# A recurrence dealt out anew over phases and engines in a one-core RWKV-7 and attention trunk

## What was changed

Behind the inv phases TensorE runs the recurrence of tile i - 1 ahead of the merge of tile i, and the filler of an inv phase stays only in k = 2 and k = 17, so a tile has 8 fillers where it had 12. In "out" the products that need u_tok come after those that don't. The bonus products go from k = 2 to k = 10 (their ScalarE copy from k = 3 to 11, the GpSimd product that they read from k = 0 to 8), the norms of kk from k = 2 to 1, and ScalarE's first key copies from k = 2 to 1. Centring is a sum in k = 0 and one operation in k = 1 that multiplies by -1/64 and adds, in place of a sum, a multiplication and a subtraction in k = 0; square, variance, roots and normalization each come one phase later. The scaling by lnx_g and lnx_b goes from VectorE (k = 16) to ScalarE (k = 16). What VectorE still does of the output comes in k = 17 and 18, as before.

```diff
@@ pe_rec @@
         for k in range(SLOTS):
+            states_first = PHASES[k][0] == "inv"
+            if tile_of(i - 1) and states_first:
+                pe_states(pe, i - 1, k)
             if tile_of(i):
                 pe_merge(pe, i, k)
             if tile_of(i + 1) and k == 0:
                 pe_logits(pe, i + 1)
             if tile_of(i) and k in (1, 2):
-                pe_by_token(pe, i, k)
-            if tile_of(i + 1) and k == 2:
+                pe_key_tokens(pe, i, k)
+            if tile_of(i + 1) and k == 1:
                 pe_norms(pe, i + 1)
-            if tile_of(i - 1):
+            if tile_of(i - 1) and not states_first:
                 pe_states(pe, i - 1, k)
+            if tile_of(i) and k == 10:
+                pe_bonus(pe, i)
@@ pe_merge, phase "inv" @@
-                if part == 0:
+                if part == 0 and k in (2, SLOTS - 3):
                     pe_filler(pe, bank)
@@ pe_states, step "out" @@
+                in_y, in_state = claim(pe, ("y", f, n)), claim(pe, ("state", f, n))
+                pe.matmul(ps[:, in_y, 0:P], ra[:, b, R_OF, ts], state_p[:, :, :], start=True, stop=False)
+                for hh in range(2):
+                    pe.matmul(ps[:, in_y, hh * HD:(hh + 1) * HD], score(f, hh, n, "kr"), v_of(f, n, hh), start=False, stop=False)
+                pe.matmul(ps[:, in_state, 0:P], bk_tok[:, b, n, 1, :], v_tok[:, n, f * P:(f + 1) * P], start=True, stop=False)
                 emptied(pe, ("u", f, n))
-                bank = claim(pe, ("state", f, n))
-                pe.matmul(ps[:, bank, 0:P], bk_tok[:, b, n, 0, :], u_tok[:, :, :], start=True, stop=False)
-                mm = pe.matmul(ps[:, bank, 0:P], bk_tok[:, b, n, 1, :], v_tok[:, n, f * P:(f + 1) * P], start=False, stop=True)
+                mm = pe.matmul(ps[:, in_state, 0:P], bk_tok[:, b, n, 0, :], u_tok[:, :, :], start=False, stop=True)
                 fill(mm, ("state", f, n))
-                bank = claim(pe, ("y", f, n))
-                pe.matmul(ps[:, bank, 0:P], ra[:, b, R_OF, ts], state_p[:, :, :], start=True, stop=False)
                 for hh in range(2):
-                    out = ps[:, bank, hh * HD:(hh + 1) * HD]
-                    pe.matmul(out, score(f, hh, n, "kr"), v_of(f, n, hh), start=False, stop=False)
-                    mm = pe.matmul(out, score(f, hh, n, "br"), u_tok[:, hh, :], start=False, stop=hh == 1)
+                    mm = pe.matmul(ps[:, in_y, hh * HD:(hh + 1) * HD], score(f, hh, n, "br"), u_tok[:, hh, :], start=False, stop=hh == 1)
                 fill(mm, ("y", f, n))
@@ act_rec @@
-            if tile_of(i - 2) and k == 1:
+            if tile_of(i) and k in (1, 3):
+                act_key_tokens(act, i, k)
+            if tile_of(i - 2) and k == 2:
                 act.wait_ge(S("y_centred"), i - 1)
                 act.activation(r_t[:, i - 2, :], k_t[:, i - 2, :], ACT.Square).then_inc(S("y_squared"), 1)
-            if tile_of(i) and k in (2, 3):
-                act_by_token(act, i, k)
-            if k == 3:
+            if k == 4:
                 act_roots(act, i + 1, i - 2, chain)
+            if tile_of(i) and k == 11:
+                act_bonus(act, i)
...
+            if tile_of(i - 2) and k == 16:
+                act_scaled(act, i - 2)
@@ act_scaled, new @@
+        act.wait_ge(S("var_made"), f + 1)
+        bank = filled(act, ("y_t", f))
+        read(act.activation(r_t[:, f, :], flat_pair(bank), ACT.Identity, scale=col("lnx_g", f), bias=col("lnx_b", f)), ("y_t", f))
@@ pool_rec, pool_prepare @@
-            if tile_of(i) and k == 0:
+            if tile_of(i) and k == 8:
                 pool.wait_ge(S("k_decayed"), i + 1)
                 pool.tensor_tensor(k_t[:, i, :], r_t[:, i, :], k_t[:, i, :], MUL).then_inc(S("rk_made"), 1)
...
-        if k == 4:
+        if k == 5:
             pool.wait_ge(S("kk_root"), f + 1)
@@ dve_rec @@
                 if k == 0:
+                    dve_sums(dve, i - 2, chain)
+                elif k == 1:
                     dve_centre(dve, i - 2, chain)
-                elif k == 2:
+                elif k == 3:
                     dve_variance(dve, i - 2)
-                elif k == 4:
+                elif k == 5:
                     dve_normed(dve, i - 2)
@@ dve_sums, dve_centre @@
-        chain(dve.tensor_reduce(stats[:, 0, :], groups, AX.X, ADD))
-        chain(dve.tensor_scalar(stats[:, 0, :], stats[:, 0, :], 1.0 / HD, None, MUL))
-        dve.tensor_tensor(groups, groups, stats[:, 0, :].unsqueeze(2).broadcast_to([P, 2 * NT, HD]), SUB).then_inc(S("y_centred"), 1)
+        chain.mark(dve.tensor_reduce(stats[:, 0, :], k_t[:, f, :].rearrange("p (g i) -> p g i", i=HD), AX.X, ADD))
...
+        chain.wait()
+        dve.scalar_tensor_tensor(groups, stats[:, 0, :].unsqueeze(2).broadcast_to([P, 2 * NT, HD]), -1.0 / HD, groups, MUL, ADD) \
+           .then_inc(S("y_centred"), 1)
@@ dve_output @@
         if step == 0:
-            dve.wait_ge(S("var_made"), f + 1)
-            bank = filled(dve, ("y_t", f))
-            read(dve.tensor_scalar(out_f, flat_pair(bank), col("lnx_g", f), col("lnx_b", f), MUL, ADD), ("y_t", f))
-        elif step == 1:
             emptied(dve, ("y_t", f))
```

More of the change, by code:

```diff
@@ L452, in build @@
                 take(("bk_tok", i, 1), 5)
+            if tile_of(i + 1) and k == 1:
+                take(("ss", i + 1), 6, 2)
             if tile_of(i) and k == 2:
                 take(("bk_tok", i, 2), 4)
-                take(("bonus", i), 5)
-            if tile_of(i + 1) and k == 2:
-                take(("ss", i + 1), 6, 2)
             if tile_of(i - 1):
@@ L469, in build @@
                         take((step, i - 1), 5 if step == "s_out" else 7)
+            if tile_of(i) and k == 10:
+                take(("bonus", i), 7)
             if tile_of(i + 1) and k >= FIRST_GRAM:
@@ L1222, in pe_rec, with pe_filler @@
                 pe_output(pe, i - 2, OUTPUT_AT[k])
-    def pe_filler(pe, bank, n=2 * P):
-        pe.matmul(ps[:, bank, 0:n], ident, table[:, 0:n], start=True, stop=True)
+    def pe_filler(pe, bank):
+        pe.matmul(ps[:, bank, 0:2 * P], ident, table[:, 0:2 * P], start=True, stop=True)
     def pe_logits(pe, f):
@@ L1268, in pe_grams, with pe_key_tokens @@
             fill(mm, ("gram", f, hh, u))
-    def pe_by_token(pe, f, k):
+    def pe_key_tokens(pe, f, k):
         for j in ((0, 1) if k == 1 else (2,)):
@@ L1278, in pe_by_token, with pe_bonus @@
             fill(mm, ("bk_tok", f, j))
[L1279 to L1284, removed]
+    def pe_bonus(pe, f):
+        pe.wait_ge(S("rk_made"), f + 1)
+        bank = claim(pe, ("bonus", f))
+        for t in range(NT):
+            mm = pe.matmul(ps[:, bank, 2 * t:2 * t + 2], k_t[:, f, t * P:(t + 1) * P], rk_heads[:, f, :], start=True, stop=True)
+        fill(mm, ("bonus", f))
     PACKED = range(1, len(LEVELS) - 1)
@@ L1482, in act_rec, with act_key_tokens @@
                 act_seeds(act, i + 1)
-    def act_by_token(act, f, k):
-        for j in ((0, 1) if k == 2 else (2,)):
+    def act_key_tokens(act, f, k):
+        for j in ((0, 1) if k == 1 else (2,)):
             bank = filled(act, ("bk_tok", f, j))
@@ L1490, in act_by_token, with act_bonus, act_scaled @@
                                 ps[:, bank, 0:2 * nt * P].rearrange("p (t q n) -> p t q n", t=nt, q=2), ACT.Copy), ("bk_tok", f, j))
[L1491 to L1495, removed]
+    def act_bonus(act, f):
+        bank = filled(act, ("bonus", f))
+        if f >= 3:
+            act.wait_ge(S("sv_made"), f - 2)
+        read(act.activation(bonus[:, f % 3, :, :], ps[:, bank, 0:2 * NT].rearrange("p (t h) -> p t h", h=2), ACT.Copy), ("bonus", f))
+    def act_scaled(act, f):
+        act.wait_ge(S("var_made"), f + 1)
+        bank = filled(act, ("y_t", f))
+        read(act.activation(r_t[:, f, :], flat_pair(bank), ACT.Identity, scale=col("lnx_g", f), bias=col("lnx_b", f)), ("y_t", f))
     def act_sigmoids(act, f):
@@ L1600, in pool_rec @@
                 pool.memset(state_p[:, :, :], 0.0).then_inc(S("state_zeroed"), 1)
-            if tile_of(i) and k == 0:
-                pool.wait_ge(S("k_decayed"), i + 1)
-                pool.tensor_tensor(k_t[:, i, :], r_t[:, i, :], k_t[:, i, :], MUL).then_inc(S("rk_made"), 1)
             if tile_of(i - 1) and k == 6:
@@ L1623, in pool_rec @@
                     .then_inc(S("state_s_made"), 1)
+            if tile_of(i) and k == 8:
+                pool.wait_ge(S("k_decayed"), i + 1)
+                pool.tensor_tensor(k_t[:, i, :], r_t[:, i, :], k_t[:, i, :], MUL).then_inc(S("rk_made"), 1)
     def stream_of_row():
@@ L1685, in dve_rec @@
                 dve_grams(dve, i + 1, k - FIRST_GRAM)
-            if tile_of(i - 2) and k >= 16:
-                dve_output(dve, i - 2, k - 16)
+            if tile_of(i - 2) and k >= 17:
+                dve_output(dve, i - 2, k - 17)
             if i == NF and k == 4:
@@ L1697, in small @@
                 dve_x_lo(dve, "o", k, r_t[:, k, :])
+        dve_sums(dve, f, chain)
```

(14 more changed lines are left out.)

## The program it belongs to

```python
def step(S, inp):                                   # wkv7_scan
    r_t, w_t, k_t, v_t, a_t, b_t = inp
    sa = jnp.einsum('bhij,bhj->bhi', S, a_t)
    S = S * w_t[:, :, None, :] + sa[..., None] * b_t[:, :, None, :] + v_t[..., None] * k_t[:, :, None, :]
    y = jnp.einsum('bhij,bhj->bhi', S, r_t)
    return S, y
...
kk = k * k_k
kk = kk / jnp.maximum(jnp.sqrt(jnp.sum(kk * kk, axis=-1, keepdims=True)), 1e-12)
k = k * (1.0 + (a - 1.0) * k_a)
y, S = wkv7_scan(r, decay, k, v, -kk, kk * a, S0)
mean = jnp.mean(y, axis=-1, keepdims=True)
var = jnp.mean(jnp.square(y - mean), axis=-1, keepdims=True)
yn = (y - mean) * lax.rsqrt(var + GN_EPS)
yn = yn * lnx_g + lnx_b
yn = yn + jnp.sum(r * k * r_k, axis=-1, keepdims=True) * v
out = (yn.reshape(B, T, D) * g) @ w_o
```

## Where the time went without the edit

| | before |
|---|---|
| median of 3 runs | 2263.91 us (2261.14 to 2292.01) |
| the profiled execution, time and span | 2260.84 us, 2259.0 us |
| busy PE, DVE, ACT, POOL in the span | 2049.1, 1331.1, 744.4, 181.1 us |
| mean granted clock of TensorE | 0.943 |
| first and last filler product | 280.8 us, 793.2 us |

### Profiler output for the unedited kernel

One profiled execution on the slowest core, in us unless ns is written; L12 is line 12 of the kernel. 1 busy time (PEld: TensorE's weight loads), 2 busy tenths in 40 slices (PEclk: granted clock), 3 DMA queues, 4 the chain that ended last, 5 costly groups with the idle time before them and its releaser, 6 DMA issues.

```text
span 2259.0 us, 37768 instructions
## 1 busy us (share of the span) xinstructions
PE 2049.1 (91%) x15740; PEld 1900.3 (84%) x15740; DVE 1331.1 (59%) x2123; ACT 744.4 (33%) x1290; POOL 181.1 (8%) x183
## 2 busy tenths in 40 slices
PE   2989878888888869989999998999899989999996
PEld 2988857776677758989999998999568989999996
DVE  7675466676776434787436754425674887436754
ACT  3443243433333321422212223323683422212212
POOL 3000222212122000000000000000330000000000
PEclk9999888888998858999999999999999999999998
DMA  2211000000000031122222122241642121222121
GB/s 106 92 58 62 10 1 14 2 13 13 14 12 11 8 114 57 57 75 71 71 84 75 68 71 86 76 159 42 242 182 94 57 75 71 71 85 75 68 71 59
DMA packets 30328, 150.73 MB, mean 67 GB/s; under 512 B 4784, under 2 KB 7600, under 8 KB 17872
## 3 DMA queue, kind: packets, MB, share of 16 engines
q1 hardware_dynamic: 30160, 148.32, 18.5%
HBM read 137.84 MB, written 10.47 MB: 66 GB/s over the span
## 4 chain that ended last, share of the span: by engine, by line
PE 71%; DVE 9%; ACT 3%; issue 3%; DMA 0%; DVEq 0%; POOL 0%; ACTq 0%; SPq 0%; POOLq 0%
PE ps L609 16%; PE ps L611 16%; PE ps L610 16%; PE ps L1340 3%; PE ps L1226 2%; PE ps L1302 1%; PE ps L1949 1%; PE ps L1371 1%; DVE gram L1749 1%; PE ps L1325 1%; PE ps L1969 1%; PE ps L673 1%; PE ps L675 1%; PE ps L674 1%; PE ps L1938 1%
## 5 line engine op out<-in xcount | busy, mean ns | idle before, releaser
L609 PE MATMUL ps<-x_hi,w_hi 128*128 128x320 f32 x2208 | 691.4, 313 | 67.5 <-DVE x_lo L727 41.4
L610 PE MATMUL ps<-x_lo,w_hi 128*128 128x320 f32 x2208 | 688.4, 312 | 0.0
L611 PE MATMUL ps<-x_hi,w_lo 128*128 128x320 f32 x2208 | 688.2, 312 | 0.0
L609 PEld LDWEIGHTS ps<-x_hi,w_hi 128*128 128x128 f32 x2208 | 420.8, 191 | 73.4 <-issue 47.8
L604 DVE TENSOR_TENSOR w_lo<-raw,w_hi 128x2048 fp32r<-128x2048 f32 (+2 forms) x110 | 229.8, 2090 | 411.1 <-ACT w_hi L598 411.0
L610 PEld LDWEIGHTS ps<-x_lo,w_hi 128*128 128x128 f32 x2208 | 420.6, 191 | 0.2
L611 PEld LDWEIGHTS ps<-x_hi,w_lo 128*128 128x128 f32 x2208 | 420.5, 190 | 0.0
L598 ACT ACTIVATE w_hi<-raw 128x2048 fp32r<-128x2048 f32 (+2 forms) x110 | 192.3, 1748 | 421.4 <-PE ps L611 419.2
L611 PE MATMUL ps<-hid_hi,w_lo 128*128 128x320 f32 x704 | 217.4, 309 | 0.0
L609 PE MATMUL ps<-hid_hi,w_hi 128*128 128x320 f32 x704 | 217.4, 309 | 0.0
L610 PE MATMUL ps<-hid_lo,w_hi 128*128 128x320 f32 x704 | 217.4, 309 | 0.0
(11 more groups left out here) (262 smaller groups left out, 3033.8 us busy)
## 6 DMA issues: line engine op xcount, KB each, us to landing
raw<-in_w_gate SPq DMA_DIRECT2D x22, 1024.0 KB, 4.8
raw<-in_w_up SPq DMA_DIRECT2D x22, 1024.0 KB, 4.8
raw<-in_w_down SPq DMA_DIRECT2D x16, 768.0 KB, 4.3
raw<-in_w_down SPq DMA_DIRECT2D x16, 640.0 KB, 3.8
raw<-in_w_kv SPq DMA_DIRECT2D x8, 1024.0 KB, 4.8
past_k<-in_past_k SPq DMA_DIRECT2D x8, 1024.0 KB, 6.7
past_v<-in_past_v SPq DMA_DIRECT2D x8, 1024.0 KB, 4.7
raw<-in_w_r SPq DMA_DIRECT2D x4, 1024.0 KB, 7.5
```

The costliest lines, as they stand in the source:

```text
L609: pe.matmul(out, w, x, start=start, stop=False)
L610: pe.matmul(out, w, xl, start=False, stop=False)
L611: return pe.matmul(out, wl, x, start=False, stop=stop)
```

## A guess before measuring

TensorE's own stream was taken to set the pace; terms of 2.0, 2.0, 1.1 and 2.0 us made 7.1 us a round, over seven rounds 50 us off 2264 us: 2214 us, between 2185 and 2246 us.

## Measured

New time over old: 0.954, so faster.

| | before | after |
|---|---|---|
| median of the runs made together | 2273.68 us | 2169.85 us (2167.81 to 2172.12) |
| ratio after to before, 95% interval | | 0.954 (0.946 to 0.962) |
| the profiled execution, time and span | 2260.84, 2259.0 us | 2170.84, 2168.7 us |
| busy PE, DVE, ACT, POOL in the span | 2049.1, 1331.1, 744.4, 181.1 us | 1992.3, 1311.4, 745.9, 183.4 us |
| mean granted clock | 0.943 | 0.955 |

What follows compares the result with a forecast made beforehand.

Steps and rivals of the forecast that it cites:

- TensorE's stream: In a round of the recurrence: four fillers of 0.65 us go, recurrence products take their place; 2.0 us counted of 2.6.
- the clock: In three low-clock windows of a round: 5.4 us withheld, denser work ahead should give back some, 2.0 us counted.
- TensorE's stream sets the pace: Where the change acts, a round takes about 68 us; seven rounds holding merge and recurrence give 50 us off 2264 us.
- The fillers and what takes their place: Four of twelve fillers go, recurrence products precede transposes: 2.6 us, 2.0 counted, since some wait for inv_f may return.
- The two gaps: TensorE idle for inv_t (1.43 us) and bk_tok (1.06 us): earlier centring and key copies save 2.0 of 2.5 us.
- The bonus: Bonus products leave the half-clock stretch, where they took 2.26 us, and cost half of that elsewhere: 1.1 us.
- The rival: Before the first pre, TensorE idles anew, the clock falls longer, time stays near 2270 us; chance 0.41 for within 2%.

## Review

### Why the gain was nearly twice the forecast

The main cause: a steady round of the recurrence shrank from 68.3 to 54.7 us, and 11.2 of these 13.6 us went from its start, the stretch from the first off to the off of level 2 (26.2 to 14.9 us). There the old kernel had stalls, thin work and a granted clock of 0.79 and 0.66; the new one has a clock of 1.00 there, in five of the six rounds between the first and the last. With this part of the change alone, TensorE's order (the recurrence ahead of the transposes, the out products that need u_tok last) and fillers put back, the kernel took 2199.13 us, 0.971 of before, against 0.954 for the whole change; TensorE's order and fillers alone gave 0.994.

A round is cut into four stretches: from the first off to the first pre, from there to the off of level 2 (these two are the start), to the first gram, and to the next first off. Stretches that ran at the full clock let the terms be told apart, as a chain of rounds:

| | a round, us | difference |
|---|---|---|
| before | 68.3 | |
| before, put together at the full clock (13.47 + 7.48 + 27.35 + 14.80) | 63.1 | 5.2 |
| start rearranged, old order, twelve fillers, full clock | 59.0 | 4.1 |
| the same with the recurrence first and out rearranged, full clock | 54.6 | 4.4 |
| the change with its 8 fillers, put together at the full clock (8.50 + 6.43 + 23.71 + 14.76) | 53.4 | 1.2 |
| the change as it ran, third stretch at 0.93 | 54.7 | -1.3 |

The two lines put together are estimates, as their stretches come from several runs. The 13.47 us are the first stretch of the old kernel with fillers in its idle gaps, the 7.48 us the second stretch with the start alone rearranged (at 0.66 it took 9.97 us there, 10.00 in the old kernel), and the 23.71 us the third stretch of the change with the centring and the key copies put back. The other lines are single rounds of one execution each.

The forecast came to 7.1 us a round, and 13.6 were measured. Two terms carry most of the difference: TensorE's stream (2.0 counted, 5.6 measured) and the clock (2.0 counted, 3.9 left in the end). Point by point:

- TensorE's stream sets the pace, and the rounds of merge and recurrence are where the time goes: right. 88.9 of the 90.3 us between the spans lie between the first and the last filler.
- The fillers and what takes their place, counted as 2.0 us of the 2.6 that four fillers of 0.65 us would take: this step failed most. It priced the fillers alone and put the new order at nothing. The order is worth 4.4 us a round: the out products now stand where TensorE waited for inv_f, and those that need u_tok come last, and waits of 3.4 us a round for off, ra, inv_f and state_p are gone. The four fillers are worth 1.2 us at the full clock, 0.3 each. With them put back the kernel took 2175.88 us, 0.961 of before (0.956 to 0.965), which can't be told from 0.954 (0.946 to 0.962). Without them a steady round lost 1.3 us to a lower clock in its third stretch; that the fillers hold the clock there isn't shown.
- The clock, 2.0 us a round counted, of 5.4 withheld in three windows: the direction was right, the size a guess of about a third. In the start 5.2 us came back; 1.3 were lost anew in the third stretch. That the same instructions take that much longer was seen inside one execution: with the centring and the key copies put back the second stretch took 11.12 us in a round at clock 0.54 and 6.43 in a round at 1.00.
- The two gaps, 2.0 us: right that they go, too large in worth. With centring and key copies put back the first stretch took 9.81 us against 8.50, so 1.3 us. The forecast was that 1.7 us of VectorE's work ahead of inv_t go; the trace before has 0.74 us of multiplication and 2.12 of subtraction there, 2.9 together. The subtraction took 2.12 us beside the GpSimd product of 1.54 us, and 0.82 us, in the old three operations, where that product stood in a later phase.
- The bonus, 1.1 us, as half of 2.26 us at the half clock: the saving is there, the reason is not. At the full clock the bonus takes 1.18 us in its old place and 1.23 in its new, so the half that was counted is clock time, counted once more. What the move is worth at the full clock was measured together with the norms: with both put back a round took 55.1 us where the change's stretches give 53.4, so 1.7 us for the two.
- The rival, that fewer fillers and the square on ScalarE would open a new idle stretch ahead of the first pre and let the clock fall longer: the wait there is as before, 1.3 us, and in five of six rounds the clock did not fall there; in the sixth it did, and the second stretch took 9.93 us at 0.61 for 6.43. For the first round, in which no recurrence runs beside the merge, the rival had it right as to the fillers: it took 58.1 us where it took 56.2, at a clock of 0.63 against 0.77, and with the four fillers put back 53.4 us at 0.72. In the eight traces it took 53.4 to 56.2 us in the four kernels with twelve fillers or more, and 58.1 to 61.7 in the four with eight.

Of the 4.1 us of the rearranged start, the centring with the key copies and the bonus with the norms account for 1.3 and 1.7, each measured in the changed kernel. What makes up the other 1.1 us stays open; the scaling on ScalarE and the later phases of square, roots and normalization weren't run by themselves.

The terms were added as if they were independent, and they aren't. With TensorE's order alone, in one round the clock in the start was 0.67 and 0.50, so a gain of 3.6 us in the third stretch came to 1.3 us of the round; in the one round of that run whose second stretch had the full clock, the round took 61.4 us against 68.3.

What makes the clock fall at a given place is still open. Not the bonus products alone: in the old kernel's round they start at 611.49 us, and the clock was at 0.50 from 610.37 us on. Not idle gaps alone: filling those of the old start with six more fillers put the first stretch at 1.00, and then the second was at 0.57 (before: 0.66); the withheld time went from 6.8 to 5.2 us, the kernel to 0.993 of before. Putting back either the bonus products or the centring brought the low clock into some rounds and not into others of the same execution. The Trainium skill (TensorE: Matmul & The Clock Gate, "What's actually happening") states that the gate follows how busy TensorE has been. The first stretch with its gaps filled agrees (0.79 to 1.00); the second, with the same instructions as before and a clock that didn't rise (0.66 to 0.57), doesn't bear it out.

### What to carry to other kernels

Before counting products, cut a round at the same instructions and read the granted clock of each stretch: length times the missing share is more than the time at stake there, as 5.2 of 6.8 us came back here. Put real work that is ready in front of what waits for another engine: here that order was worth 4.4 us a round. A filler in that place has to be paid from the clock: four of them cost 1.2 us at the full clock, and without them a steady round lost 1.3 us to a lower clock and the first round took 4.7 us more. Don't add the terms of several rearrangements when the clock lies under all of them: here one alone gave 0.994 and the other 0.971, together 0.954.

### What the runs showed of the hardware

A VectorE operation with two inputs in SBUF ran 1.3 us longer beside a GpSimd product of two SBUF tiles: the same subtraction took 2.12 us beside it and 0.82 us without. The Trainium skill (SBUF — State Buffer, "Who interferes with whom") states that VectorE's second SBUF input goes through the read interface that GpSimd uses, so that the one waits for the other; the 1.3 us agree with that.

The low clock of TensorE wasn't a property of the instructions: two rounds of one execution with the same instructions had 0.50 and 1.00 in the same stretch.
